# ScalarE's instruction order in the filter pipeline of a hybrid decoder step, and one VectorE subtract in place of two

## What was changed

- The rounding of the differences leaves `turn_high` for a function `diff_high`. In step s ACT now issues `turn_high(s+3)`, then, at the end of a unit, `middle_out`, and then `diff_high(s+2)`, a step behind.
- `blocks_out` is cut into its even and its odd half. After each unit but the last they are issued in the two following steps, behind `turn_high` and `diff_high`; for the last unit both come after the loop.
- In the `EARLY` loop the SSM's gelu, the rounding of w1 and the rounding of its sums are issued after groups 26, 27 and 28; before, it was rounding of w1 after 26, gelu and then sums after 27.
- DVE's two subtracts of 256 and 255 columns are one subtract with an outer dimension of 2 (and one memset of one column in place of one of two). For this the slot's parts are laid out 292 columns apart, not 290, and POOL clears one more column per slot.
- POOL clears slots 2 and 3 and fills slot 2 ahead of two gathers, not after them; DVE does the same with `turn_low(2)` and `raw_copy(0, 1)`.

```diff
--- before.py
+++ after.py
@@ -190,7 +190,7 @@
 
 STEPS = 32
 AHEAD = 3
-SLOT = 4 * 290 + 2 * 288
+SLOT = 4 * 290 + 2 * 288 + 2
 SECOND = {0: (0,), 1: (1,), 2: (2, 3), 3: (4,)}
 VALUES_AT = (10, 13, 16, 19)
 
@@ -373,11 +373,11 @@
 
         def x_mid(s, part, rounded=True):
 
-            return x_slot(s, rounded)[:, 290 * part:290 * part + 290]
+            return x_slot(s, rounded)[:, 292 * part:292 * part + 290]
 
         def x_diff(s, part, rounded=True):
 
-            return x_slot(s, rounded)[:, 580 + 578 * part:580 + 578 * part + 578]
+            return x_slot(s, rounded)[:, 582 + 578 * part:582 + 578 * part + 578]
 
         def diff_cols(u, d):
 
@@ -915,7 +915,8 @@
 
             def clear_slot(s):
 
-                eng.memset(at(x_slot(s, True).bitcast(F32), 289, [[290, 2]]), 0.0).then_inc(S["slots_clear"], 1)
+                eng.memset(x_slot(s, False)[:, 291:292], 0.0)
+                eng.memset(at(x_slot(s, True).bitcast(F32), 289, [[292, 2]]), 0.0).then_inc(S["slots_clear"], 1)
 
             def xp_put(s):
 
@@ -974,11 +975,11 @@
                 xp_put(s)
             eng.wait_ge(*done(("mg1", KC - 1)))
             eng.wait_ge(*done(("ng", 0)))
-            gather_cmp(2)
-            gather_cmp(3)
             clear_slot(2)
             xp_put(2)
             clear_slot(3)
+            gather_cmp(2)
+            gather_cmp(3)
             for s in range(STEPS - AHEAD):
                 xp_put(s + AHEAD)
                 if s in (4, 12):
@@ -1189,13 +1190,16 @@
 
             def turn_high(s):
 
-                u = s // 8
                 eng.wait_ge(S["raw_turned"], s + 1)
                 if s < 4:
                     eng.wait_ge(*past("slots_clear", s + 1))
                 eng.activation(x_mid(s, 1, False)[:, 0:256], item_bank(("turn", s))[:, 1:512:2], ACT.Copy).then_inc(S["turn_copied"], 1)
                 eng.wait_ge(S["turn_copied"], 2 * s + 1)
                 eng.activation(x_mid(s, 0)[:, 0:256], x_mid(s, 1, False)[:, 0:256], ACT.Copy).then_inc(S["turn_copied"], 1)
+
+            def diff_high(s):
+
+                u = s // 8
                 if u % 2 == 0:
                     eng.wait_ge(*past("xp_put", 2 * xp_steps(s)))
                 eng.wait_ge(*past("d_made", s + 1))
@@ -1232,22 +1236,24 @@
                 if TOK_AT <= i < TOK_AT + 5:
                     keep_tokens(2 * (i - TOK_AT))
                     keep_tokens(2 * (i - TOK_AT) + 1)
-                if i == GELU_AT:
+                if i == GELU_AT - 1:
                     eng.wait_ge(S["y_in"], 16 * 16)
                     for c in range(4):
                         eng.activation(zsu[:, c, :].rearrange("p (k i) -> p i k", i=L), y_back[:, c, :].rearrange("p (i k) -> p i k", i=L),
                                        ACT.Gelu_apprx_tanh).then_inc(S["z_ready"], 1)
-                if i == GELU_AT - 1:
+                if i == GELU_AT:
                     eng.wait_ge(S["gate_moved"], 128)
                     for q in range(4):
                         cmp_weights_high(q)
-                if i == GELU_AT:
+                if i == GELU_AT + 1:
                     eng.wait_ge(S["gate_moved"], 192)
                     for q in range(2):
                         cmp_sums_high(q)
                 if i == GELU_AT + 2:
                     turn_high(0)
                     turn_high(1)
+                    diff_high(0)
+                    diff_high(1)
             turn_high(2)
             def unit_second(i):
 
@@ -1273,31 +1279,34 @@
                     eng.wait_ge(S["hid_done"], 6 * u + h + 1)
                     eng.activation(M2[:, h, 0:width(u, "M")], bank(h)[:, 0:width(u, "M")], ACT.Copy).then_inc(S["m2_kept"], 1)
 
-            def blocks_out(u):
+            def blocks_out(u, odd):
 
                 kv = u // 2
-                if u:
+                if u and not odd:
                     eng.wait_ge(S["c2_done"], SECOND[u - 1][-1] + 1)
-                for odd in range(2):
-                    for h in range(2):
-                        bias = pb[:, 2 * kv + h:2 * kv + h + 1]
-                        eng.wait_ge(*past("y_summed", 4 * u + 2 * odd + h + 1))
-                        y = Y[odd][:, h, :]
-                        if u % 2 == 0 and not odd:
-                            link(eng.activation(bias, y[:, 288:289], ACT.Copy))
-                        if u % 2 == 0:
-                            n = 16 - odd
-                            eng.activation(Hq[:, h, :].rearrange("p (a b) -> p a b", b=CB_P)[:, :, odd:CB_P:2],
-                                           y[:, 256:288].rearrange("p (a b) -> p a b", b=16)[:, :, 0:n], ACT.Gelu_apprx_tanh, bias=bias)
-                        n = 32 - odd
-                        ins = eng.activation(H[:, h, :].rearrange("p (a b) -> p a b", b=CB_S)[:, :, odd:CB_S:2],
-                                             y[:, 0:256].rearrange("p (a b) -> p a b", b=32)[:, :, 0:n], ACT.Gelu_apprx_tanh, bias=bias)
-                        if odd:
-                            ins.then_inc(S["hid_taken"], 1)
+                for h in range(2):
+                    bias = pb[:, 2 * kv + h:2 * kv + h + 1]
+                    eng.wait_ge(*past("y_summed", 4 * u + 2 * odd + h + 1))
+                    y = Y[odd][:, h, :]
+                    if u % 2 == 0 and not odd:
+                        link(eng.activation(bias, y[:, 288:289], ACT.Copy))
+                    if u % 2 == 0:
+                        n = 16 - odd
+                        eng.activation(Hq[:, h, :].rearrange("p (a b) -> p a b", b=CB_P)[:, :, odd:CB_P:2],
+                                       y[:, 256:288].rearrange("p (a b) -> p a b", b=16)[:, :, 0:n], ACT.Gelu_apprx_tanh, bias=bias)
+                    n = 32 - odd
+                    ins = eng.activation(H[:, h, :].rearrange("p (a b) -> p a b", b=CB_S)[:, :, odd:CB_S:2],
+                                         y[:, 0:256].rearrange("p (a b) -> p a b", b=32)[:, :, 0:n], ACT.Gelu_apprx_tanh, bias=bias)
+                    if odd:
+                        ins.then_inc(S["hid_taken"], 1)
 
             for s in range(STEPS):
                 if s + AHEAD < STEPS:
                     turn_high(s + AHEAD)
+                if s % 8 == 7:
+                    middle_out(s // 8)
+                if s + AHEAD <= STEPS:
+                    diff_high(s + AHEAD - 1)
                 if s == 1:
                     eng.wait_ge(S["kvt_done"], 11)
                     for t in range(TILES + 1):
@@ -1307,15 +1316,16 @@
                     weights_high_v(VALUES_AT.index(s))
                 if s - 1 in VALUES_AT:
                     sums_high_v(VALUES_AT.index(s - 1))
+                if s >= 8 and s % 8 < 2:
+                    blocks_out(s // 8 - 1, s % 8)
                 if s >= 8 and s % 8 == 3:
                     for i in SECOND[s // 8 - 1]:
                         unit_second(i)
-                if s % 8 == 7:
-                    middle_out(s // 8)
-                    if s == STEPS - 1:
-                        eng.wait_ge(S["cmax_done"], 1)
-                        eng.activation(ce[:, :, 0:CB_P], cs[:, :, 0:CB_P], ACT.Exp, scale=0.125).then_inc(S["cexp_done"], 1)
-                    blocks_out(s // 8)
+                if s == STEPS - 1:
+                    eng.wait_ge(S["cmax_done"], 1)
+                    eng.activation(ce[:, :, 0:CB_P], cs[:, :, 0:CB_P], ACT.Exp, scale=0.125).then_inc(S["cexp_done"], 1)
+            for odd in range(2):
+                blocks_out(STEPS // 8 - 1, odd)
             unit_second(4)
 
             for half in range(2):
@@ -1647,9 +1657,8 @@
                 if s < 4:
                     eng.wait_ge(*past("slots_clear", s + 1))
                 eng.wait_ge(S["turn_copied"], 2 * s + 1)
-                tt(d[:, 0:256], x[:, 0:511:2], odd, ALU.subtract)
-                eng.memset(at(d, 289, [[256, 2]]), 0.0)
-                tt(d[:, 290:545], x[:, 2:511:2], odd[:, 0:255], ALU.subtract).then_inc(S["d_made"], 1)
+                eng.memset(d[:, 545:546], 0.0)
+                tt(at(d, 0, [[289, 2], [1, 256]]), at(x, 0, [[0, 2], [2, 256]]), at(odd, 0, [[-1, 2], [1, 256]]), ALU.subtract).then_inc(S["d_made"], 1)
                 eng.wait_ge(S["turn_copied"], 2 * s + 2)
                 eng.wait_ge(*past("d_made", s + 1))
                 tt(x_mid(s, 1)[:, 0:256], x[:, 1:512:2], f32(x_mid(s, 0)[:, 0:256]), ALU.subtract).then_inc(S["turn_split"], 1)
@@ -1928,8 +1937,8 @@
             diff_low(1)
             eng.wait_ge(*done(("mg1", KC - 1)))
             eng.wait_ge(*done(("ng", 0)))
+            turn_low(2)
             raw_copy(0, 1)
-            turn_low(2)
             for s in range(STEPS):
                 u = s // 8
                 if s + AHEAD < STEPS:
```

## The computation

```python
def compress(rows, pe, w1, w2):
    b, length = rows.shape[:2]
    n_chunks = length // CMP_STRIDE          # stride 16
    r = CMP_BLOCK // CMP_STRIDE              # block 32
    n_cmp = n_chunks - r + 1
    ch = rows[:, :n_chunks * CMP_STRIDE].reshape(b, n_chunks, CMP_STRIDE, N_KV_HEADS, HEAD_DIM)
    blocks = jnp.concatenate([ch[:, i:i + n_cmp] for i in range(r)], axis=2)
    blocks = blocks + pe[:, None, :]
    flat = jnp.transpose(blocks, (0, 1, 3, 2, 4)).reshape(b, n_cmp, N_KV_HEADS, CMP_BLOCK * HEAD_DIM)
    return jax.nn.gelu(flat @ w1) @ w2
```

## The kernel as it stood

| | |
|---|---|
| median of 3 runs | 1084.13 us (1083.38 to 1084.77) |
| profiled execution | 1084.57 us, span 1082.8 us |
| mean granted TensorE clock | 0.978 |
| PE busy | 1020.8 us (94%) |
| PEld (weight load) busy | 966.1 us (89%) |
| DVE busy | 698.4 us (65%) |
| ACT busy | 511.9 us (47%) |
| POOL busy | 280.8 us (26%) |
| chain that ended last, by engine | PE 72%, DVE 12%, ACT 7%, issue 4% |

### Profiler output for the unedited kernel

The page is one execution under the profiler, slowest core; times in us unless marked ns, Lnnn a source line. Parts: engine busy times, 40 slices in busy tenths (PEclk is TensorE's granted clock), DMA queues, the critical chain, the costliest instruction groups (busy, mean ns, idle before and its releaser), DMA issues.

```text
span 1082.8 us, 20610 instructions
## 1 busy us (share of the span) xinstructions
PE 1020.8 (94%) x8173; PEld 966.1 (89%) x8173; DVE 698.4 (65%) x1488; ACT 511.9 (47%) x961; POOL 280.8 (26%) x199
## 2 busy tenths in 40 slices
PE   5999999997989889988899999999999989999997
PEld 4899999996989866665899989999999989999997
DVE  5896886215788537763476999988989841011643
ACT  5456322246666367865423465655555642221422
POOL 3532332333232000021434510000000154444340
PEclk9999999999999899999999999999999999999998
DMA  9544273764638005247624123333333423233302
GB/s 232 134 114 100 71 236 100 227 193 150 242 47 113 1 7 213 102 134 237 178 83 137 40 59 98 98 98 99 99 112 97 124 83 90 73 93 94 117 1 83
DMA packets 164587, 124.75 MB, mean 115 GB/s; under 512 B 21187, under 2 KB 153771, under 8 KB 162700
## 3 DMA queue, kind: packets, MB, share of 16 engines
q1 hardware_dynamic: 160828, 106.63, 35.8%
q0 software_dynamic: 3456, 16.78, 4.4%
q10 hardware_dynamic: 208, 0.03, 0.0%
HBM read 109.66 MB, written 15.69 MB: 116 GB/s over the span
## 4 chain that ended last, share of the span: by engine, by line
PE 72%; DVE 12%; ACT 7%; issue 4%; SPq 2%; DMA 2%; POOL 1%; DVEq 0%; ACTq 0%; POOLq 0%
PE pair L2358 11%; PE pair L2360 11%; PE pair L2359 11%; PE pair L2537 7%; PE pair L2539 7%; PE pair L2538 7%; DVE arena L1582 3%; PE pair L2365 3%; DVE arena_r L1582 2%; PE pair L2736 2%; DMA ring<-in_w_in 2%; PE pair L2723 1%; PE pair L2685 1%; SPq L758 1%; ACT arena L1352 1%
## 5 line engine op out<-in xcount | busy, mean ns | idle before, releaser
L944 POOL TENSOR_TENSOR ring_r<-ring,ring_r 128x1024 fp32r<-128x1024 f32 (+2 forms) x79 | 196.5, 2490 | 535.9 <-ACT ring_r L1075 512.8
L2358 PE MATMUL pair<-arena_r,ring_r 128*128 128x272 f32 (+1 forms) x976 | 286.6, 294 | 7.1 <-ACT arena L1136 3.1
L2360 PE MATMUL pair<-arena_r,ring_r 128*128 128x272 f32 (+1 forms) x976 | 284.3, 291 | 0.0
L2358 PEld LDWEIGHTS pair<-arena_r,ring_r 128*128 128x128 f32 (+1 forms) x976 | 183.9, 188 | 8.6 <-ACT arena L1136 3.7
L2360 PEld LDWEIGHTS pair<-arena_r,ring_r 128*128 128x128 f32 (+1 forms) x976 | 183.7, 188 | 0.6
L2359 PE MATMUL pair<-uT_r,ring_r 128*128 128x272 f32 (+1 forms) x592 | 171.0, 289 | 0.0
L2359 PE MATMUL pair<-arena_r,ring_r 128*128 128x272 f32 x480 | 139.0, 289 | 0.0
L1075 ACT ACTIVATE ring_r<-ring 128x1024 fp32r<-128x1024 f32 (+2 forms) x79 | 80.7, 1024 | 97.9 <-PE pair L2360 75.2
L1582 DVE TENSOR_TENSOR arena<-arena 128x256 f32<-128x256 f32 (+6 forms) x152 | 100.0, 680 | 20.6 <-DMA arena<-in_cmp_w_k 17.4
L2359 PEld LDWEIGHTS pair<-uT_r,ring_r 128*128 128x128 f32 (+1 forms) x592 | 110.5, 187 | 0.8
L2359 PEld LDWEIGHTS pair<-arena_r,ring_r 128*128 128x128 f32 x480 | 91.2, 190 | 0.0
(11 more groups left out here) (424 smaller groups left out, 2483.3 us busy)
## 6 DMA issues: line engine op xcount, KB each, us to landing
ring<-in_w_in SPq DMA_DIRECT2D x26, 512.0 KB, 4.4
ring<-in_w_ffn_gate SPq DMA_DIRECT2D x21, 512.0 KB, 3.9
ring<-in_w_ffn_up SPq DMA_DIRECT2D x21, 512.0 KB, 3.9
ring<-in_w_ffn_down SPq DMA_DIRECT2D x16, 512.0 KB, 3.8
gate_spill<-arena SPq DMA_DIRECT2D x16, 272.0 KB, 4.7
ring<-in_w_o SPq DMA_DIRECT2D x8, 512.0 KB, 3.7
ring<-in_w_ple_gate SPq DMA_DIRECT2D x8, 512.0 KB, 3.9
arena<-gate_spill SPq DMA_DIRECT2D x2, 1904.0 KB, 10.6
```

What stands on the lines that cost most here:

```text
L944: eng.tensor_tensor(ring_r[:, n % RING, 0:slab_size(n)], ring[:, n % RING, 0:slab_size(n)], hi, ALU.subtract).then_inc(S["slab_split"], 1)
L2358: eng.matmul(out, w_hi, x_hi(k)[:, cols], start=n == 0, stop=False)
L2360: ins = eng.matmul(out, w_lo, x_hi(k)[:, cols], start=False, stop=n == len(steps) - 1)
```

## Measured

Change in run time: -0.85%.

The changed kernel took 1076.31 us (median; 1072.84 to 1077.80), against 1084.77 us for the kernel before in the same rounds: a ratio of 0.9915, 95% interval 0.989 to 0.9939. Run again later, beside the experiments, it took 1073.99 us, ratio 0.9918 (0.9892 to 0.9943).

A forecast was written before the change was run, and what follows sets the result against it. The prediction took PE as the nearest bound, though starved at the start and ends of units. Start 2, ends of units 1.5, DVE 1 and clock 0.5 summed to 5 us, giving 1079.2 us, range 1075.0 to 1082.6.

The forecast's parts named there:

- Start: Start of the filter pipeline: of 6.2 us PE idle, 2 us gained as gelu, weights and sums spread and POOL clears slots earlier.
- the 3.1 us wait for a late projection eviction: Start of the filter pipeline: PE's wait of 3.1 us for a late eviction was to shrink, within the 2 us claimed.
- the way to a slower kernel: Gelu with table switches ahead of group 27's eviction stalls PE beyond its saving, low clock follows: 1087 us; slower had chance 0.05.
- That third turn: Start of the filter pipeline: the wait for the third turn was to shrink, within the 2 us claimed.
- Ends of units: Filter pipeline: M's eviction no longer behind a rounding, eight activations no longer ahead of next copies; 1.5 us gained.
- the wait for the eviction of M: Ends of units: a wait of 2.4 us which, with idle time of two later windows, should give 1.5 us.
- The 17.1 us row: Filter pipeline: DVE waits 17.1 us in the stage for ACT's copy of the middle part.
- VectorE: 1 us was claimed: Filter pipeline steps: two subtracts become one, 0.1 us less in each of 32 steps, half where DVE sets pace; 1 us.
- the row of 748 ns: DVE in the filter pipeline: group of mostly 512 columns, taken as the single subtract's time against two of 423 ns.
- Clock: Filter pipeline windows: a clock of 0.84 for 10 us costs 1.6 us, a third comes back; 0.5 us gained.
- The gain reaches the end: Stages behind the filter pipeline: bound by PE, nothing added to PE, so the 5 us gain should reach the end.

## Afterwards

### Why the prediction was right in direction and range, and too small in two of its terms

**The main cause.** The kernel gained 0.85% (1084.8 to 1076.3 us) where 0.46% had been forecast, and measured again it took 1074.0 us (a ratio of 0.9918), just below the range. It gained because PE starves less, and runs at the low clock less, in the filter pipeline. From ScalarE's last projection eviction to its last eviction of M (the product of the middle rows), called the stretch here, the profiled executions took 110.6 us before and 102.3 us after: PE's idle time went from 10.0 to 5.8 us (6.4 us in a second trace), and the clock lost some 5.5 us before and 2.0 us after; the clock's part is the less sure one. The two re-orderings together make it: with ScalarE's new order in the steps and the new order at the start, and with the two subtracts left as they were, the kernel took 1074.7 us (0.9918, 0.9894 to 0.9941), which is the whole gain. The single subtract is not needed for it. ScalarE's new order alone on the kernel before cut the stretch to 104.3 us, PE's idle time in it to 7.6 us, and the kernel from 1083.9 to 1080.6 us (ratio 0.9967, 0.9939 to 0.9994), a bit over a third of the gain.

**The parts do not add up.** With ScalarE's order in the steps put back, and the rest of the change kept, the stretch grew to 108.2 us, but the kernel took 1076.9 us (0.994, 0.9921 to 0.996), which is 2 to 3 us more than with it and not clear of none. So 0.6% of gain was left without the order that gives 0.33% alone, and no part is shown to be the largest. Each part removes waits that the others also shorten: PE's transposes of the gathered rows waited for VectorE 3.3 us before, 1.7 us with the order alone, 2.1 us with order and subtract but the old start, 2.0 us with subtract and new start but the old order, and 0.4 and 1.1 us in two traces with everything. A share for each part therefore depends on the order in which they are added.

**Start: 2 us were claimed.** With the old start put back in the changed kernel it took 1077.1 us (0.9933, 0.9906 to 0.9961), some 1.5 us more, so the size fits, though the interval also allows none. PE's idle time bears it out: from 260 to 270 us it was 2.3 to 3.4 us in four kernels with the old start and 0.9 to 1.1 us in six executions with the new one. But the mechanism was half wrong. The prediction had the 3.1 us wait for a late projection eviction shrink; it became 3.5 us (2.9 us in the second trace), one group earlier, because gelu and two table loads of 1.28 us each now stand ahead of the eviction of group 27. The Trainium skill, "ScalarE: Activation LUTs", in "What ACT_TABLE_LOAD costs", puts the load itself at about 1283 ns, and the trace agrees. This stall is what the prediction had named as the way to a slower kernel; it came, but in place of the old wait and not on top of it. What was won: VectorE waited 0.9 us for the gathered rows and not 9.2 us, and ScalarE's copy of the third turn waited 0.4 us for GpSimd and not 1.8 us. That third turn the prediction had named.

**Ends of units: 1.5 us were claimed, and this term was too small.** PE's idle time in the stretch fell by 4.2 us. The claimed part, the wait for the eviction of M, was 2.4 us and left 2.0 us, now for VectorE's sums, which stand next in the same chain. The larger part was not in the sum: the transposes' wait of 3.3 us for VectorE to let go of their PSUM bank, which fell to 0.4 and 1.1 us. Behind it stands a round trip. VectorE cannot subtract before ScalarE has copied, and ScalarE did not copy the next turn before it had waited, mostly 0.5 to 1.1 us, for VectorE's differences and rounded them. With the rounding a step behind, ScalarE's wait for the differences fell from 20.4 us to none in the stretch, and VectorE's waits for the copy fell from 20.5 us (17.1 and 3.4) to 13.2 us. The 17.1 us row had been read in the prediction, but was not turned into a term. That the round trip alone made the transposes wait is not shown: with only the rounding put back ahead of the next copy, ScalarE waited 20.2 us for differences again, but the transposes waited for VectorE for 0.5 us only. PE's idle time was back at 9.9 us all the same, 5.6 us of it ahead of the matmuls of the MLP's second layer, where the kernel before and the changed one have 2.3 us.

**VectorE: 1 us was claimed.** The pair of subtracts took 0.77 us, the single one 0.69 us, and VectorE's busy time in the stretch fell by 2.0 us. Putting the two subtracts back in the changed kernel cost nothing that the times show (1074.7 us against 1074.0 and 1076.3 us), and the single one alone gave a ratio of 0.9989 (0.9968 to 1.0011). The prediction took 2 x 423 ns against 748 ns, which gives nearly the same difference by chance: it left out that the two overlap, and the row of 748 ns mixes 512 columns (684 ns) with 578 and 1024. The saving is there on VectorE, and the times do not show it.

**Clock: 0.5 us was claimed, 3.5 us measured in the profiled pair.** This is the term most off, and the least sure. It is not simply a matter of less idle time: with the single subtract alone PE idled 10.9 us in the stretch, more than before, at a clock of 0.98. And two executions of one program, with the rounding put back ahead of the next copy, took 107.1 us at a clock of 0.98 and 111.0 us at 0.94 in the stretch, with 9.9 and 9.8 us idle, and 1076.0 and 1087.3 us in all. So the 3.5 us may be a matter of which executions were traced. The Trainium skill, "TensorE: Matmul & The Clock Gate", Part 1, says that the gate's watching runs free of the kernel, so that one kernel meets it differently from run to run; the pair of executions shows such a difference, and not what sets it. Times multiplied by the mean clock, a rough measure, still fall, from 1062 us to 1055 and 1057 us, so by it 5 to 7 us of the gain do not rest on the clock.

**The gain reaches the end, it was said, since the stages behind are bound by PE.** This held in the profiled pair: of the 8.3 us won in the stretch the span kept 7.0 us. It is less sure than it sounds, though. The part behind the pipeline's tail, which no version touches, took between 692.0 and 698.7 us in the ten traces, a spread nearly as large as what the change won in the pipeline.

**What stays open.** With only the rounding put back ahead of the next copy (the halves of gelu still spread), the kernel took 1084.7 us, more than with ScalarE's whole old order (1076.9 us), though its stretch was 107.1 us at a clock of 0.98 and 111.0 us at 0.94, against 108.2 us at 0.95. PE's idle time in it is 2 us more (9.9 against 7.9 us). The trace of a slower execution shows the low clock as the rest of the loss; why its executions meet the low clock so often (8 of 11 at 0.979 or less) was not found. The new start alone was not run, so what it gives by itself is open; with the single subtract, and without ScalarE's new order, it gave 0.6%.

### What to carry to other kernels

When an in-order engine waits inside a step for what its partner makes from its last output, let it do the next step's hand-over first and the rest a step behind; look for "idle before" of both partners that name each other, and turn that row into a term of the sum. Do not expect parts of a re-ordering to add up: judge them by PE's idle time in a stretch between two instructions that all versions share, and compare the length of the stretch only at like clocks, and totals only with enough executions, as the clock moved one program by 3.9 us in the stretch and by 11 us in all. A shorter instruction on an engine that waits for another may buy nothing: here VectorE was busy for 2.0 us less, and the times did not show it.

### What the runs showed of the hardware that was not expected

- The same kernel, before, ran from 1076.5 us at a mean granted clock of 0.985 to 1088.4 us at 0.977. Over its 29 executions a hundredth of the mean clock goes with about 10 us (a straight line through them), as much as the change, but it does not fix the time: at 0.980 they took from 1080.2 to 1086.2 us.
- The low clock comes in clusters: the slower of the two executions of one program had four windows of 10 us in a row at 0.83, 0.74, 0.84 and 0.57, where the other had one at 0.83 and three at 1.00. By the end of them the slower one was 4.7 us behind.
- Two VectorE subtracts of 423 ns back to back took 0.77 us, not 0.85 us, so an instruction's own duration overstates its part by some 0.08 us.
